# Seven sub-products for a 2x2 block product: the four-sum variant, 18 first-stage and 7 second-stage f tiles

### What does this kernel compute?

```python
def swiglu(x, w_gate, w_up, w_down):
    return (jax.nn.silu(x @ w_gate) * (x @ w_up)) @ w_down

def layer_forward(x, conv_buf, lru_h, pool_buf, mem_k, mem_v, pos0, p):
    x = x + 0.5 * swiglu(rmsnorm(x, p['ffn1_norm']), p['ffn1_w_gate'], p['ffn1_w_up'], p['ffn1_w_down'])
    h = rmsnorm(x, p['mix_norm'])
    proj = h @ p['w_in']
    ...
    x = x + jnp.concatenate([y_lru, y_pool], axis=-1) @ p['w_out']
    x = x + cross_attend(rmsnorm(x, p['xattn_norm']), mem_k, mem_v, p['xattn_wq'], p['xattn_wo'])
    x = x + 0.5 * swiglu(rmsnorm(x, p['ffn2_norm']), p['ffn2_w_gate'], p['ffn2_w_up'], p['ffn2_w_down'])
    return x, conv_buf, lru_h, pool_buf
```

### Which lines change?

The set of 7 sub-products is another: four sums of the inputs (once per pair of blocks) and four of the weights (per f tile), in chains of two. Three sub-products are copied out of PSUM by ScalarE, and later sub-products add onto them in the same bank; VectorE has three additions per f tile that read PSUM, where it had five. Odd and even f tiles are two strands whose sub-products may alternate on TensorE. The f tiles are now 4 to 21 of f1A (4 to 14 before), 15 to 21 of f1B (none before) and 2 to 21 of f2B (as before). In f1B the weight sums and the product for `a` of block B1 are made by GpSimd; two of the ten slabs are lent from the end of f1A's gate and up tiles to the last tile of f1B, one for weight sums, one for an input sum. Buffers move: the sums of f1A lie in R, the memory work in the second half of xT, so that the loads of x for B0 and B1 wait for the end of that work, and R is free for the side work only after the last `a` of f1A. The history load waits for the end of f1B's `a`, and the side work of B0 starts after a norm sum of f2A.

```diff
-AHEAD = {("f1", "A"): 6, ("f2", "B"): 7}
+AHEAD = {("f1", "A"): 6, ("f1", "B"): 5, ("f2", "B"): 7}
 NSLAB = 10
 SINGLE = ("F1B0", "F1B1", "MA0", "MA1", "MB0", "MB1", "F2A0", "F2A1", "F2B0", "F2B1", "ZA0", "ZA1")
 ASCOME = ("F1A0", "ZB1b")
-SEVEN = {("f1", "A"): range(4, 15), ("f2", "B"): range(2, 22)}
+SEVEN = {("f1", "A"): range(4, 22), ("f1", "B"): range(15, 22), ("f2", "B"): range(2, 22)}
+POOLED = {("f1", "B"): (1,)}
+USE = {1: 5, 2: 6, 3: 7, 4: 3}
...
+    C.sums = {("f1", "A"): [quarter(r(1024 * i, 1024)) for i in range(4)],
+              ("f1", "B"): [quarter(C.RS[:, 0:1024]), None, quarter(C.RS[:, 1024:2048]), C.hF[:, 0:4, 512:1024]],
+              ("f2", "B"): [quarter(r(1024 * i, 1024)) for i in range(4)]}
+    C.wsum = {("f1", "A"): [r(4096 + 256 * i, 256).bitcast(BF16) for i in range(8)],
+              ("f2", "B"): [r(4096 + 256 * i, 256).bitcast(BF16) for i in range(12)]}
+    C.stage = {("f1", "A"): [even(r(6144 + 512 * i, 512)) for i in range(3)] + [even(C.RS[:, 512 * i:512 * i + 512]) for i in range(3)] + [flat(C.qS), flat(C.oS)],
+               ("f1", "B"): [flat(C.qS), flat(C.oS), spread(C.a), spread(C.hF), even(C.sgt[0][:, :]), even(C.sgt[1][:, :])],
+               ("f2", "B"): [even(C.RS[:, 512 * i:512 * i + 512]) for i in range(4)] + [flat(C.qS), flat(C.oS), even(r(7168, 512))]}
...
+    def weight(self, F, f, i, key):
+        C, T = self.C, self.T
+        w, u = C.slabs[T.slabs[key][0]], T.units.get((F, f, i))
+        if i in (11, 12, 21, 22):
+            o = {21: 0, 22: 512, 11: 1024, 12: 1536}[i]
+            return w[:, o:o + 512]
+        if u is None:
+            return w[:, 0:512] if i == 1 else w[:, 1536:2048]
+        if F == ("f1", "B"):
+            return C.slabs[T.lent[0]][:, 512 * u:512 * u + 512]
+        return C.wsum[F][u]
+
+    def total(self, F, i):
+        C, T = self.C, self.T
+        if C.sums[F][i - 1] is None:
+            return C.slabs[T.lent[1]][:, :].rearrange("p (k t) -> p k t", k=4)
+        return C.sums[F][i - 1]
 
...
+    def product(self, F, t, fl, m, key, slot, pair):
+
+        C, f = self.C, THIRDS[t][0] + fl
+        c0, c1 = FCOL[pair[0]], FCOL[pair[1]]
+        b11, b21, b22 = C.hF[:, 0:4, c0:c0 + 512], C.hF[:, 4:8, c0:c0 + 512], C.hF[:, 4:8, c1:c1 + 512]
+        w = lambda i: self.weight(F, f, i, key)
+        if m == 1:
+            self.slab(key)
+            left, right, seen = w(11), b11, ("h", pair[2], 3)
+        elif m == 2:
+            left, right, seen = w(12), b21, ("h", pair[2], 3)
+        elif m == 3:
+            left, right, seen = w(4), b22, ("h", pair[3], 3)
+            self.pe.wait_ge(*self.ev("wsum", F, f, 4))
+            self.pe.wait_ge(*self.ev("kept", F, t, fl, 5))
+        elif m == 4:
+            left, right, seen = w(22), self.total(F, 4), ("hsum", F, 4)
+            self.pe.wait_ge(*self.ev("c22", F, t, fl))
         elif m == 5:
-            left, right = sums(1), lambda k: high(c1, k)
-        elif m == 3:
-            left, right = w[:, 1024:1536], total(3)
-        elif m == 1:
-            left, right = sums(4), total(0)
-        elif m == 4:
-            left, right = w[:, 512:1024], total(4)
-            self.pe.wait_ge(*self.ev("kept", F, t, fl, 2))
+            left, right, seen = w(1), self.total(F, 1), ("hsum", F, 1)
+            self.pe.wait_ge(*self.ev("wsum", F, f, 1))
         elif m == 6:
-            left, right = sums(2), total(1)
-            self.pe.wait_ge(*self.ev("c12", F, t, fl))
+            left, right, seen = w(2), self.total(F, 2), ("hsum", F, 2)
+            self.pe.wait_ge(*self.ev("wsum", F, f, 2))
+            self.pe.wait_ge(*self.ev("kept", F, t, fl, 1))
         else:
-            left, right = sums(3), total(2)
-            self.pe.wait_ge(*self.ev("kept", F, t, fl, 5))
+            left, right, seen = w(3), self.total(F, 3), ("hsum", F, 3)
+            self.pe.wait_ge(*self.ev("wsum", F, f, 3))
+            self.pe.wait_ge(*self.ev("kept", F, t, fl, 6))
         if f == SEVEN[F][0]:
-            self.pe.wait_ge(*self.ev(*{2: ("h", pair[2], 3), 5: ("h", pair[3], 3), 3: ("hsum", F, 3), 1: ("hsum", F, 0),
-                                       4: ("hsum", F, 4), 6: ("hsum", F, 1), 7: ("hsum", F, 2)}[m]))
-        more = m in (4, 6, 7)
-        ps = C.psb[slot[0]] if more else self.room(slot)
+            self.pe.wait_ge(*self.ev(*seen))
+        fresh = m in (1, 2, 5)
+        ps = self.room(slot) if fresh else C.psb[slot[0]]
         for k in range(4):
-            ins = self.pe.matmul(ps[:, :], left[:, 128 * k:128 * k + 128], right(k), start=(k == 0 and not more), stop=(k == 3), skip_group_check=more)
-        if more or m == 1:
+            ins = self.pe.matmul(ps[:, :], left[:, 128 * k:128 * k + 128], right[:, k, :], start=(k == 0 and fresh), stop=(k == 3), skip_group_check=not fresh)
+        if m in (2, 3, 4):
             ins.then_inc(*self.filled(slot, "m", F, t, fl, m))
         else:
             ins.then_inc(*self.up("part", "m", F, t, fl, m))
...
+    def weight_sum(self, F, f, i, key, fr):
+
+        e = self.dve
         e.wait_ge(*self.ev("slab", key))
         for k in fr:
             e.wait_ge(*self.ev(*k))
-        half = w.rearrange("p (a h c) -> p a h c", a=2, h=2)
-        e.tensor_tensor(out[:, 0:1024].rearrange("p (a c) -> p a c", a=2), half[:, :, 0, :], half[:, :, 1, :], ALU.add)
-        e.tensor_tensor(out[:, 2048:2560], w[:, 1024:1536], w[:, 512:1024], ALU.add)
-        e.tensor_tensor(out[:, 1024:2048], w[:, 0:1024], w[:, 1024:2048], ALU.subtract).then_inc(*self.up("wsum", "wsum", F, f))
+        left, right, op = {3: (11, 21, ALU.subtract), 2: (22, 3, ALU.subtract), 1: (21, 22, ALU.add), 4: (12, 2, ALU.subtract)}[i]
+        if i in (2, 4):
+            e.wait_ge(*self.ev("wsum", F, f, right))
+        e.tensor_tensor(self.weight(F, f, i, key), self.weight(F, f, left, key), self.weight(F, f, right, key), op).then_inc(*self.up("wsum", "wsum", F, f, i))
 
...
+        if i in (2, 4):
+            e.wait_ge(*self.ev("hsum", F, {2: 3, 4: 2}[i]))
+        left, right, op = {1: (b12, b11, ALU.subtract), 3: (b22, b12, ALU.subtract), 2: (self.total(F, 3), b11, ALU.add), 4: (b21, self.total(F, 2), ALU.subtract)}[i]
+        e.tensor_tensor(self.total(F, i), left, right, op).then_inc(*self.up("hsum", "hsum", F, i))
 
...
+    def gate_second(self, F, t, fl, slot, tile):
+        C, e = self.C, self.dve
+        e.wait_ge(*self.ev("m", F, t, fl, 7))
+        e.wait_ge(*self.ev("kept", F, t, fl, 5))
+        e.tensor_tensor(C.stage[F][tile], eight(C.psb[slot[0]][:, :]), C.stage[F][tile], ALU.add).then_inc(*self.up("partial", "c22", F, t, fl))
+
+    def up_second(self, F, t, fl, slot, tile):
+        C, e = self.C, self.dve
+        e.wait_ge(*self.full(slot))
+        e.wait_ge(*self.ev("kept", F, t, fl, 6))
+        e.tensor_tensor(C.stage[F][tile], eight(C.psb[slot[0]][:, :]), C.stage[F][tile], ALU.add).then_inc(*self.taken(slot, "c12", F, t, fl))
 
...
+    def weight_sum_pool(self, F, f, i, key, fr):
+
+        e = self.pool
+        e.wait_ge(*self.ev("slab", key))
+        for k in fr:
+            e.wait_ge(*self.ev(*k))
+        left, right, op = {3: (11, 21, ALU.subtract), 2: (22, 3, ALU.subtract), 1: (21, 22, ALU.add), 4: (12, 2, ALU.subtract)}[i]
+        if i in (2, 4):
+            e.wait_ge(*self.ev("wsum", F, f, right))
+        e.tensor_tensor(self.weight(F, f, i, key), self.weight(F, f, left, key), self.weight(F, f, right, key), op).then_inc(*self.up("wsump", "wsum", F, f, i))
+
+    def hidden_pool(self, F, t, fl, b, i, gate, up, fr):
+        C, e, f0 = self.C, self.pool, FCOL[b]
+        for k in fr:
+            e.wait_ge(*self.ev(*k))
+        e.wait_ge(*self.ev("silu", F, t, fl, i))
+        e.wait_ge(*self.ev("c12" if i else "c11", F, t, fl))
+        e.tensor_tensor(eight(C.a[:, fl, f0:f0 + 512]), C.stage[F][gate], C.stage[F][up], ALU.mult).then_inc(*self.up("hpool", "a", F, t, fl, b))
+
...
-    hM, yM, R = Buffer([]), Buffer([]), Buffer([("fold", "qk", 3), ("fold", "vo", 2), ("fold", "vo", 3), ("vout", 7)])
+    hM, yM, R = Buffer([]), Buffer([]), Buffer([("a", ("f1", "A"), 2, 6, "A0"), ("a", ("f1", "A"), 2, 6, "A1")])
...
+                for i in (3, 2, 1, 4):
+                    place = i in (1, 4) and F == ("f1", "B")
+                    fr = ([("wsum", F, f, 3)] if i == 1 else [("m", F, t, fl, 2)]) if place else []
+                    if i == 4 and place:
+                        K.begin(late_sum(F, f, key, fr), (1,))
+                        continue
+                    g = yield need(eng, ("slab", key), *([("wsum", F, f, {2: 3, 4: 2}[i])] if i in (2, 4) else fr), hold=[] if place else [WS[F]], rank=(0, 9) if eng == DVE else (1,))
+                    if not place:
+                        T.units[F, f, i] = g.which[0]
+                        fr = g.fr
+                    if eng == DVE:
+                        E.weight_sum(F, f, i, key, fr)
+                    else:
+                        E.weight_sum_pool(F, f, i, key, fr)
+
```

(98 more changed lines are left out.)

210 lines of the change are left out of this document (67 added, 143 removed).

### Where does the old version spend its time?

How to read it: one execution, slowest core, us unless ns; L and a number is a source line. 1 busy time by engine, 2 the same in 40 slices (tenths; PEclk the granted TensorE clock), 3 DMA queues, 4 the chain that set the end, 5 groups by cost and what they waited for, 6 DMA issues and landing times.

```text
span 1332.9 us, 25159 instructions; the slowest of 8 cores (1326.0 to 1332.9 us)
## 1 busy us (share of the span) xinstructions
PE 1303.4 (98%) x7856; PEld 678.2 (51%) x7856; DVE 873.2 (66%) x1654; ACT 600.8 (45%) x1068; POOL 147.6 (11%) x311
## 2 busy tenths in 40 slices
PE   7999999999999999999999999999999999999995
PEld 2456655545446444555544456444554445555554
DVE  5685574467655766557677556757645688786777
ACT  3341550434864287434638725485344353031324
POOL 1111110001011100101010111111112000000000
PEclk8999999999999999999999999999999999999998
DMA  7899997527545654279697987979689854744203
GB/s 192 162 164 180 182 179 153 135 48 108 99 99 117 120 97 84 63 159 154 111 142 128 145 166 164 165 135 151 140 165 155 142 95 79 189 76 75 43 1 143
DMA packets 49326, 170.07 MB, mean 128 GB/s; under 512 B 5680, under 2 KB 9776, under 8 KB 48176
## 3 DMA queue, kind: packets, MB, share of 16 engines
q0 software_dynamic: 39600, 141.97, 62.3%
q1 hardware_dynamic: 9600, 26.50, 5.7%
HBM read 277.75 MB, written 15.87 MB: 220 GB/s over the span
## 4 chain that ended last, share of the span: by engine, by line
PE 94%; DMA 3%; DVE 1%; ACT 0%; issue 0%; SPq 0%; DVEq 0%; ACTq 0%; POOLq 0%
PE psb L353 49%; PE psb L402 23%; PE psb L447 14%; PE psb L576 4%; DMA xT<-x 2%; PE psb L374 2%; DVE xT L1062 1%; DMA R<-mem 1%; PE psb L619 1%; DMA slab<-f1gu 1%; PE psb L462 0%; PE psb L646 0%; PE psb L632 0%; DVE R L1069 0%; ACT R L722 0%
## 5 line engine op out<-in xcount | busy, mean ns | idle before, releaser
L353 PE MATMUL psb<-hF,slab 128*128 128x512 bf16 (+1 forms) x2368 | 426.8, 337 | 4.9 <-DMA slab<-f1gu 4.9
L402 PE MATMUL psb<-a,slab 128*128 128x512 bf16 (+1 forms) x1704 | 320.9, 346 | 0.0
L353 PEld LDWEIGHTS psb<-hF,slab 128*128 128x128 bf16 x2368 | 206.7, 98 | 213.4 <-issue 22.1
L402 PEld LDWEIGHTS psb<-a,slab 128*128 128x128 bf16 x1704 | 151.2, 98 | 154.5 <-issue 3.6
L1021 DVE SCALAR_TENSOR_TENSOR xT<-psb,xT 128x512 f32<-128x512 f32 (+1 forms) x232 | 138.0, 605 | 95.5 <-PE psb L402 94.0
L948 DVE TENSOR_TENSOR a<-sgt,psb 128x512 bf16<-128x512 f32 (+1 forms) x158 | 89.4, 573 | 125.2 <-PE psb L353 80.9
L681 ACT ACTIVATE sgt<-psb 128x512 f32<-128x512 f32 (+1 forms) x158 | 78.6, 506 | 173.2 <-PE psb L353 155.3
L353 PE MATMUL psb<-hM,slab 128*128 128x512 bf16 x384 | 84.8, 379 | 0.0
L681 ACT ACT_TABLE_LOAD x46 | 59.0, 1283 | 30.0 <-PE psb L353 20.5
L707 ACT ACTIVATE hM<-xT 128x512 bf16<-128x512 f32 (+1 forms) x68 | 37.5, 586 | 52.7 <-DVE xT L1021 44.8
L353 PEld LDWEIGHTS psb<-hM,slab 128*128 128x128 bf16 x384 | 37.5, 98 | 45.2
(11 more groups left out here) (254 smaller groups left out, 1662.4 us busy)
## 6 DMA issues: line engine op xcount, KB each, us to landing
slab<-f1gu POOLq DMA_DIRECT2D x44, 512.0 KB, 7.1
slab<-f2gu POOLq DMA_DIRECT2D x44, 512.0 KB, 7.4
slab<-win POOLq DMA_DIRECT2D x30, 512.0 KB, 7.8
slab<-wout POOLq DMA_DIRECT2D x20, 512.0 KB, 7.2
slab<-qk_s POOLq DMA_DIRECT2D x16, 512.0 KB, 3.5
slab<-vo_s POOLq DMA_DIRECT2D x16, 512.0 KB, 7.6
slab<-ck POOLq DMA_DIRECT2D x16, 512.0 KB, 7.1
slab<-cv POOLq DMA_DIRECT2D x16, 512.0 KB, 8.3
```

Source lines behind the costliest of these rows:

```text
L353: ins = self.pe.matmul(out, l, r, start=(i == 0), stop=(i == len(pairs) - 1))
L402: ins = self.pe.matmul(ps[:, 0:W], dw[:, d % 2, f, :], C.a[:, f, f0:f0 + W], start=(f == 0), stop=(f == nf - 1))
```

### How long did it take before?

| | |
|---|---|
| time, median (lowest) of 3 | 1334.46 us (1334.2 us) |
| the profiled execution, its own time | 1334.44 us |
| its span, slowest core | 1332.9 us (all cores: 1326.0 to 1332.9 us) |
| mean granted TensorE clock, that core | 0.989 |
| busy: PE, VectorE, ScalarE, GpSimd | 1303.4, 873.2, 600.8, 147.6 us |
| chain that ended last: PE, DMA, VectorE | 94%, 3%, 1% |
| sub-products (L447), share of that chain | 14% |

### What was predicted before the run?

The prediction took TensorE to bound the kernel everywhere the change acts: 1334.5 us minus 12.0 us of matmuls plus 2.5 us of waits and GpSimd delays gave 1325.0 us, between 1320.0 and 1335.0 us.

### What happened to the run time?

Slower: a run takes 0.78% more time than it did.

| | before | after |
|---|---|---|
| time, median (lowest) | 1335.21 us (1334.2 us) | 1345.35 us (1343.52 us) |
| ratio to before, 95% interval | | 1.0078 [1.0063, 1.0092] |
| span of the slowest core in the profiled execution | 1332.9 us | 1343.6 us |
| spans of all cores | 1326.0 to 1332.9 us | 1335.1 to 1343.6 us |
| matmuls | 7856 | 7800 |

The account below looks back on a forecast made before the run.

Parts of the forecast that it names:

- 56 wide matmuls less, 12.0 us, all of it on the path: Four wide matmuls fewer in each of 14 f tiles, 7 per stage in the first two stages, at 0.214 us each: 12.0 us saved.
- The tiles that already ran as seven sub-products keep their count: Tiles already on seven sub-products gain nothing beyond part of the 3.8 us that sub-products wait for other engines.
- 1 us for sub-products that wait for a copy or an addition made just before: Three sub-products now wait on a fresh copy or addition; two strands should cover this, with 1 us allowed.
- 1.5 us for GpSimd in the second stage, as a late sum or load now and then: GpSimd's sums, product and slab loads just fit beside the second stage's matmuls; occasional TensorE stops cost 1.5 us.
- The guess of GpSimd's price: Second stage: four sums and one product per tile, two to three times slower than VectorE's 2.4 us: 5 to 7 us.
- Loads of x that start later cost nothing: Loads of x start later, but the DMA share falls to 0.54 by 240 to 280 us, so nothing is charged.
- The strongest way to the slower side: Last third of second stage: 35 GpSimd operations of 2 us or more hold loads; TensorE idles 15 to 20 us; about 1339 us.

### Why was the prediction wrong?

The prediction was 1325.0 us, 9.5 us faster; measured were 1345.35 us, ratio 1.0078 [1.0063, 1.0092], 10 us slower. The main cause: 12.0 us of matmuls went away, and 30.7 us of extra time on TensorE (waits for VectorE and ScalarE, and lowered clock behind some of them) came in the three stages with sub-products. 12.5 us of it are the tight order of the new sub-products in the first and the last stage, which costs even the tiles that ran as seven before; 13.4 us came with the seven f tiles added in the second stage (B0 and B1 of the first SwiGLU) and their GpSimd work; the remaining 4.8 us are mainly lowered clock and one wait of 2.0 us behind a norm. (8.2 us less elsewhere, of them 4.0 us behind the last matmul and 3.5 us of clock, make up the difference to the 10.5 us that the measured core's span grew.)

- **56 wide matmuls less, 12.0 us, all of it on the path.** Right. The program has 7800 matmuls in place of 7856, and their sum by the spacing of a full stretch is 12.0 us less on the measured cores.
- **"The tiles that already ran as seven sub-products keep their count", and 1 us for sub-products that wait for a copy or an addition made just before.** This step failed: in place of 1 us such waits took 12.5 us, 7.5 in the last stage and 5.0 in the first. The last stage has the same 20 tiles with the same matmuls and cost 8.0 us more; 7.5 us of that are waits ahead of two of the seven sub-products, 0.15 to 0.4 us in most tiles. In the set used before, two or more others stood between a sub-product and the one that it needed, and these waits were nil. In the new set one group of about 0.87 us stands between the sixth and the seventh, which adds onto the copy of the sixth, in most tiles of the last stage, and one between the seventh and the fourth, which needs VectorE's sum over it; and the planner, the part of the program that fixes the order from estimated times, took TensorE work up to 0.15 us before it was ready. The two strands of odd and even tiles were there, but gave no more than one sub-product of the next tile between, and in many tiles none. With only the planner changed, so that at least two stand between in most tiles, the kernel took 1335.67 us (1.0015 of before, [1.0003, 1.0026]), 8.4 us less by the ratios, and the waits of the last stage were 0.2 us. So the order is shown to be worth 8 us in all: 8.5 us in the last stage and 3.5 in the first were won, and 3.0 lost in the second, where in the new order one VectorE instruction of 0.69 us took 6.55 us beside GpSimd and TensorE waited 4.6 us behind it. Of the 9.3 us that the first stage lost, 5.0 us were such waits; the others are mainly 2.0 us of one wait behind a norm on ScalarE, and a clock at half (1.2 GHz) for 6.8 us from within a stop of 4.2 us (the core measured before had two stops of 2.0 us there and no lowered clock).
- **1.5 us for GpSimd in the second stage, as a late sum or load now and then.** This term was mis-sized. TensorE's extra time there grew by 13.4 us. With the order spaced and those seven tiles put back to eight products, the kernel took 1331.15 us (0.9982 of before), and the stage's extra time fell from 19.5 to 3.2 us. So these tiles save 6.0 us of matmuls and cost 16.3 us in that order. The guess of GpSimd's price was fair: 1.24 us for a bf16 sum of 128x512 against 0.42 us on VectorE, 1.26 us for the fp32 product against 0.69 us, in sum 6.2 us per tile. The Trainium skill (GPSIMD Engine Reference, Engine selection) puts such two-input operations at about twice VectorE's time; the trace has 2.9 times for bf16 and 1.8 times for fp32. What the prediction didn't have was the effect on VectorE: 17 of its instructions took 14.5 us more than their like, one of them 4.03 us in place of 0.68, and none did so before. That GpSimd alone does this is shown by 36 additions on GpSimd whose values nothing needs: they lengthened VectorE instructions by 30.7 us in sum and the kernel by 25.5 us. The Trainium skill (SBUF — State Buffer, SBUF: two separate sides) says that of a GpSimd operation and a VectorE operation in a two-port mode or with two SBUF inputs (these against a GpSimd operation that reads SBUF) the one that starts first has the shared port pair for its whole length, and the other is blocked. The trace agrees as to who is blocked: 15 of the 17 lengthened instructions have two inputs in SBUF (the other two are a cast and a multiplication by a scalar), and the VectorE sums that read PSUM kept their 0.69 us beside GpSimd. In length it goes further, as the instruction of 4.03 us was held for three whole GpSimd operations and not for one.
- **How much of the second stage's loss is GpSimd's is open.** With the sums on VectorE and nothing lengthened, its extra time was still 12.3 us, against 16.5 with GpSimd and 3.1 before. So giving the sums to VectorE saves 4 us net, and 9 us come with the seven sub-products there with either engine: VectorE and ScalarE carry mixer and attention of A0 and A1 in the same stretch, and one wait of 2.0 us in the changed kernel is a copy that stood behind the attention's exponentials on ScalarE. VectorE's own added work is in the 9 us and the order differed between these kernels, so this is no clean split.
- **Loads of x that start later cost nothing.** Right, but hardly put to the test: the loads were issued from 208.6 to 247.7 us, and from 203.0 to 254.4 us before. In the 80 us behind the first stage TensorE's extra time is 0.8 us, as before.
- **The strongest way to the slower side** named GpSimd and that stage, with 1339 us. The place was right, the reason not: it wanted operations of 2 us and loads held behind sums; they took 1.25 us, and TensorE waited for no load there. The order of the sub-products was in neither.

Three kernels that kept the planner's old rule and changed the tiles (the seven-product tiles of before; the second stage back to eight) or the engine of the second stage's sums took 1363 to 1368 us, 18 us and more above the changed kernel, because the sample tokens' attention fell behind into the last stage, whose extra time was 28 to 36 us (in two of them one wait of 9.4 and 11.1 us for its load). With the order spaced, and the history load released at the end of the first stage where the second had eight products again, this was gone. Which of the two did it wasn't tried. It means that in this kernel a whole time doesn't isolate one edit, since each edit reorders everything behind it; the stretches do.

### What carries over to other kernels?

Where TensorE is full, count for every matmul group that depends on another engine's result how much other TensorE work stands between; a copy or sum of a 128x512 tile needs 0.6 to 0.7 us and its signals. Here the dependent sub-product could start 1.03 us after the end of the one that was copied and 1.18 us after the end of the one that was summed (ends counted by the spacing of 0.214 us), so one group of 0.86 us didn't cover it and two did. Before work is moved to GpSimd, look at what VectorE does in the same stretch: a row of GpSimd operations can stop a VectorE instruction for as long as the row lasts (three to five of them here), and TensorE with it. A cheaper product count is judged at the tiles that don't change as well, since the new variant is paid there too.

### What did the runs show of the hardware?

- VectorE often didn't get its turn between GpSimd operations that followed each other without a pause: one instruction of 0.69 us took 6.55 us beside five of them (1.28 and 4.46 us), another 4.03 us beside three, and each was let in when GpSimd paused or issued a load. In other places the two took turns: in the kernel with the idle additions three VectorE instructions of 0.69 us took 1.64 us each, and four additions of 1.14 us took 6.0 us. What decides between the two isn't shown.
- During or behind many stops of TensorE of 2 us and more, but not all, the granted clock fell to half (1.2 GHz), most often for 3.4 or 6.8 us: in the changed kernel at the stops of 4.2 us and 2.5 us, not at that of 2.1 us. By the matmuls that ran at half clock this took about 2.6 us in the first and 1.7 us in the second stage. In the kernel with the idle additions it took about 7 us in the second stage (20.5 us at half clock, of which TensorE stood still for 5.7), so a stop can be paid a second time.
- A wait shorter than 0.17 us ahead of a matmul doesn't show as idle time, as the end of the one before is modelled past it. 20 tiles with waits of up to 0.42 us ahead of two of their sub-products cost 7.5 us, of which the waits view showed about 1.
